# Squaring the relu of the feed-forward part on ScalarE instead of VectorE

## What was changed

The step `sq`, which multiplies a relu tile by itself and writes it to `hid`, moves from VectorE's walk of the plan to ScalarE's, where it is a Square activation. In the plan it stands right after the `relu` step of the same tile, as before, and its waits are the same. The relu keeps its own wait for the square of two tiles earlier, and nothing else is touched.

```diff
@@ block.scalar
                     if i >= 2:
                         act.wait_ge(S["sq"], i - 1)
                     act.activation(rr[:, i % 2, 0:N], main[a["m"] % 3][:, 0:N], AF.Relu).then_inc(S["mact"], 1)
+                elif kind == "sq":
+                    N = a["N"]
+                    act.wait_ge(*at("relu", key))
+                    if key[1] == 0 and a["c"] % 2 == 0:
+                        act.wait_ge(*at("xsil", (key[0] + 1, a["c"] // 2)))
+                    r = relu_of[key] % 2
+                    act.activation(hid[:, a["c"], 0:N], rr[:, r, 0:N], AF.Square).then_inc(S["sq"], 1)
@@ block.vector
-                elif kind == "sq":
-                    N, i = a["N"], a["m"]
-                    dve.wait_ge(*at("relu", key))
-                    if key[1] == 0 and a["c"] % 2 == 0:
-                        dve.wait_ge(*at("xsil", (key[0] + 1, a["c"] // 2)))
-                    r = relu_of[key] % 2
-                    dve.tensor_tensor(hid[:, a["c"], 0:N], rr[:, r, 0:N], rr[:, r, 0:N], ALU.mult).then_inc(S["sq"], 1)
```

## The computation

```python
def layer(x, ...):
    h = rmsnorm(x, g1)
    proj = h @ w_in                       # u, v, bgate, cgate, hb, z, xbc, dt
    ...                                   # three token mixers: ya, yb, yc
    x = x + jnp.concatenate([ya, yb, yc], axis=-1) @ w_out
    f = jnp.square(jax.nn.relu(rmsnorm(x, g2) @ w_ff1))   # 1024 -> 4096
    x = x + f @ w_ff2                                     # 4096 -> 1024
```

## The kernel as it stood

| what | value |
|---|---|
| time, median of 3 runs | 3510.26 us (3506.59 to 3757.49) |
| the profiled execution's own time | 3540.86 us |
| its span (slowest core, core 6) | 3539.3 us |
| spans of the 8 cores | 3478.1 to 3539.3 us |
| TensorE matmul busy | 3163.7 us (89%) |
| VectorE busy | 1890.5 us (53%) |
| ScalarE busy | 1338.9 us (38%) |
| GpSimd busy | 605.0 us (17%) |
| chain that ended last | TensorE 67%, DMA 13%, VectorE 8%, issue 6%, ScalarE 5% |

### One profiled run, no edit

The page is one execution under the profiler, slowest core; times in us unless marked ns, Lnnn a source line. Parts: engine busy times, 40 slices in busy tenths (PEclk is TensorE's granted clock), DMA queues, the critical chain, the costliest instruction groups (busy, mean ns, idle before and its releaser), DMA issues.

```text
span 3539.3 us, 58741 instructions; the slowest of 8 cores (3478.1 to 3539.3 us)
## 1 busy us (share of the span) xinstructions
PE 3163.7 (89%) x17711; PEld 1680.3 (47%) x17924; DVE 1890.5 (53%) x3764; ACT 1338.9 (38%) x2723; POOL 605.0 (17%) x1140
## 2 busy tenths in 40 slices
PE   4386889999997999999899799999999999999988
PEld 2153444444454555444455455444455555544445
DVE  3344455555554555556556456465655456657543
ACT  3241434343334353434244343434343434444322
POOL 2022111111121111111111112111112111111111
PEclk8589999998899999999999999999999999999999
DMA  9789988766898778676799678776699755556575
GB/s 214 140 205 227 234 210 216 194 176 193 214 222 209 198 207 213 195 195 187 208 224 215 207 209 214 194 204 175 198 235 238 203 178 178 166 160 200 168 218 168
DMA packets 196095, 708.82 MB, mean 200 GB/s; under 512 B 24784, under 2 KB 34768, under 8 KB 191056
## 3 DMA queue, kind: packets, MB, share of 16 engines
q0 software_dynamic: 149376, 611.00, 66.2%
q1 hardware_dynamic: 46416, 94.05, 9.3%
HBM read 756.93 MB, written 130.74 MB: 251 GB/s over the span
## 4 chain that ended last, share of the span: by engine, by line
PE 67%; DMA 13%; DVE 8%; issue 6%; ACT 5%; DVEq 0%; ACTq 0%; POOL 0%; SPq 0%; POOLq 0%
PE main L682 28%; PE main L717 22%; PE main L709 7%; DMA crow_t<-crow 3%; PE main L695 2%; DMA ring<-w 2%; ACT rr L889 2%; DMA wb<-ring 2%; PE psC L728 2%; DMA wb<-w 2%; DVE h L1063 1%; PE main L688 1%; DMA ring<-wb 1%; DMA crow<-rowsb 1%; DVE crow_t L1103 1%
## 5 line engine op out<-in xcount | busy, mean ns | idle before, releaser
L682 PE MATMUL main<-h,ring 128*128 128x384 bf16 (+1 forms) x7604 | 1518.0, 357 | 60.0 <-DMA ring<-wb 35.8
L682 PEld LDWEIGHTS main<-h,ring 128*128 128x128 bf16 x7680 | 763.0, 100 | 742.8 <-issue 144.4
L717 PE MATMUL main<-hid,ring 128*128 128x384 bf16 (+1 forms) x5065 | 1015.0, 352 | 43.7 <-DVE hid L1194 24.2
L552 POOL DMA_DIRECT2D ring<-wb x900 | 482.7, 537 | 2728.9 <-PE main L682 1290.6
L717 PEld LDWEIGHTS main<-hid,ring 128*128 128x128 bf16 x5120 | 500.2, 99 | 472.2 <-issue 95.3
L889 ACT ACTIVATE rr<-main 128x384 bf16<-128x384 f32 (+1 forms) x640 | 336.5, 532 | 725.9 <-PE main L682 702.8
L1194 DVE TENSOR_TENSOR hid<-rr 128x384 bf16<-128x384 bf16 (+1 forms) x640 | 243.7, 382 | 685.0 <-ACT rr L889 683.7
L1200 DVE TENSOR_TENSOR xT<-xT,main 128x384 f32<-128x384 f32 (+1 forms) x320 | 193.8, 606 | 446.2 <-PE main L717 446.1
L1010 DVE SCALAR_TENSOR_TENSOR hid<-xe,cvt,hid 128x256 f32<-128x256 bf16 (+2 forms) x576 | 296.0, 589 | 34.8 <-ACT hid L854 34.7
L899 ACT ACTIVATE sqb<-xT 128x384 bf16<-128x384 f32 (+1 forms) x360 | 191.0, 559 | 325.6 <-DVE xT L1207 303.2
L1063 DVE SCALAR_TENSOR_TENSOR h<-xT,cvt,rstd 128x384 bf16<-128x384 f32 (+1 forms) x320 | 194.2, 664 | 8.7 <-ACT rstd L908 8.7
(11 more groups left out here) (141 smaller groups left out, 2554.6 us busy)
## 6 DMA issues: line engine op xcount, KB each, us to landing
ring<-wb POOLq DMA_DIRECT2D x900, 528.0 KB, 5.6
wb<-w POOLq DMA_DIRECT2D x148, 528.0 KB, 9.4
crow_t<-crow SPq DMA_DIRECT2D x68, 512.0 KB, 6.7
ring<-w POOLq DMA_DIRECT2D x40, 528.0 KB, 22.9
wb<-ring POOLq DMA_DIRECT2D x40, 528.0 KB, 22.1
xe<-ssm SPq DMA_DIRECT2D x36, 256.0 KB, 5.2
oss<-xe SPq DMA_DIRECT2D x36, 256.0 KB, 5.6
xT<-x SPq DMA_DIRECT2D x3, 1536.0 KB, 14.9
```

Of the source, the lines that this page charges most:

```text
L552: pool.dma_start(out=ring[:, s, :], in_=src).then_inc(W[s], 16)
L682: i = pe.matmul(out[:, 0:N], lhsT=ring[:, w % NS, c:c + 128], rhs=src[:, k, 0:N], start=(k == 0), stop=(k == 7))
L717: i = pe.matmul(out[:, 0:N], lhsT=ring[:, w % NS, k * 128:k * 128 + 128], rhs=hid[:, k, 0:N], start=(k == 0), stop=(k == 15))
```

## Expected

The prediction took TensorE to bound the kernel, busy for 89% of the span. Its terms, +27 us for att, 18 us back for hid and +8 us for the mixer, summed to +17 us, near 3527 us; forecast 3525 us, range 3488 to 3580 us.

## Measured

New time over old: 0.9889, so faster.

The changed kernel takes 3468.33 and 3470.96 us in its two undisturbed runs, against about 3509 us before: the ratio is 0.9889, with a 95% interval of 0.986 to 0.9918. (In two other runs the four cores of one die had a granted clock near 0.83; the ratio leaves those out.)

The account below looks back on a forecast made before the run.

Parts of the forecast that it names:

- TensorE bounds the kernel and ScalarE can keep the pace alone: Feed-forward up jobs: TensorE busy 89% of the span; ScalarE's relu, gap and square take 1.1 of 1.30 us per job.
- A later att costs 27 us: Start of each pass: three squares ahead of dtt make att some 1.5 us later in 16 to 20 passes, +27 us.
- The wait for hid gives 18 us back: Last square, formerly behind the mixer's products on VectorE, follows its relu at once on ScalarE; 18 of 24.2 us back.
- The mixer in the second half costs 8 us: Second up half: a mixer tile's exponential, copies and norm between ScalarE's relus, nearly covered by TensorE's mixer work, +8 us.
- The way to the other side, 3485 us: ScalarE's slack absorbs the early squares, att hardly later; hid waits vanish, VectorE's freed time shortens the mixer's chain: about 3485 us.

## Review

### Why the prediction was wrong

**The main cause of the result.** The kernel became 1.1% faster because VectorE no longer waits for each relu at the head of its queue. Before, it spent 687.0 us idle in front of squares whose relu was not ready. In part of that time mixer steps behind them had their operands, and those steps, and the steps of ScalarE that need their results, then made TensorE wait. With the squares on ScalarE but VectorE still waiting for each relu, and executing nothing there, the ratio to the kernel before is 1.0015: the whole gain is gone. With VectorE executing as much as before but not waiting, it is 0.9923, and for the change itself 0.9889. With all squares on VectorE and only placed one slot later in its order (all but the last of a half), it is 0.9762, although VectorE is still idle for 533.3 us in front of them. The Trainium skill, "DVE: scalar operands, raw-bit mode, write accounting and state across instructions", section 5, calls the queue of the DVE one in-order queue; the timeline of before agrees, with 1.69 us idle in front of a square while the next product could have run.

**TensorE bounds the kernel and ScalarE can keep the pace alone: right.** TensorE is busy for 90% of the span after the change. Square takes 523 ns at 384 and 630 ns at 512 columns (forecast from other squares: 517 and 623 ns). In the steady up jobs ScalarE had only some 0.2 us idle per pair of jobs, and TensorE waited only 1.6 us in all for a relu.

**A later att costs 27 us: right mechanism, mis-sized.** At the start of a pass TensorE waits for att, which VectorE makes from ScalarE's dtt, and three squares now stand ahead of dtt on ScalarE. The wait rose from 43.9 to 56.1 us, by 12.2 us. Two things hid in it. The squares ahead of dtt cost 19.7 us in 16 waits (1.2 us each), which is what the wait rose by when VectorE's queue kept its waits (63.6 us). And 7.5 us of that came back, because the step that makes att had itself stood behind the fourth relu in VectorE's queue; this term was not in the forecast. Two other runs give nearly the same sizes: 21.8 us for the squares (the wait is 34.3 us with those three back on VectorE) and 9.3 us for the queue (34.6 us with all squares one slot later). The forecast took 1.5 us for each of 16 to 20 passes; the waits for att are 16 (the other four passes wait for am at this place, 9.9 us before and 10.9 us after), and the 0.30 us of idle time that it was read from stood in a first pass of a layer, where ScalarE has a table load more (one of 1.28 us, at 959.65 us on that core).

**The wait for hid gives 18 us back: right in size.** It went from 24.9 to 7.8 us, by 17.1 us. The forecast saw that the last square stood behind the mixer's products, but took it as a gain of the move to ScalarE. With all squares on VectorE, one slot later except the last, the wait was 1.1 us: it was the same fault of order, and needed no move.

**The mixer in the second half costs 8 us: wrong, and this step turned the sign.** It was sized by ScalarE's extra load alone. The waits of TensorE for the mixer's steps fell instead (decT from 14.0 to 5.5 us, yc from 20.2 to 13.7 us, and from 74.5 to 60.7 us the place where one matmul waits for xdtd of VectorE and for btok, a copy of ScalarE), 28.8 us less in all where the forecast had 8 us more. With the forecast's own figures for att and hid, this alone gives 20 us less instead of 17 us more. What the runs show in place of this step is the wait in VectorE's queue. With VectorE waiting for each relu again, and executing no square, the whole gain went, though not in the same rows: decT 7.2 us, yc 17.5 us, but the wait for btok 83.0 us instead of 60.7. That copy stands on ScalarE behind a step that waits for VectorE's product crow_t, and ScalarE's idle time there was 293.2 us before, 173.1 us after and 249.4 us with those waits back. The fall of the decT wait is the part that follows VectorE's load: 11.5 us with the products executed but no waits for the relu, and 13.8 us with all squares on VectorE one slot later.

Whether a product waits in VectorE's queue was not asked: the row with VectorE idle for some 684 us in front of the squares, all of it for the relu, stood on the page. Idle time of an engine that is not the bottleneck is not free when work for the bottleneck stands ready behind it in the queue.

**The way to the other side, 3485 us: right direction, for another reason.** It wanted att hardly later and named VectorE's freed time. Att did come later (12.2 us), and the freed time is at most the smaller part: the executed products alone are worth 0.34% of the time (0.9923 against 0.9889, whose intervals overlap), the waits alone 1.26% (1.0015 against 0.9889).

**What ScalarE's squares cost.** With VectorE's queue as it was, waits and products, the kernel with the squares on ScalarE is 1.0102 times the time before. So the move itself is a loss of about 1%, as the forecast had it in kind, and the freed queue of VectorE is worth 2.1%. The forecast missed this second and larger part. With only the first three squares of each first half back on VectorE, ahead of dtt, the kernel takes 3445.6 us (0.9784).

**What stays open.** The kernel with three squares back on VectorE is about 37 us faster than the change. How these split between the shorter wait (21.8 us), the granted clock and the loads was not separated. Nor is the 0.34% of the executed products clear of the noise.

### What to carry to other kernels

Look at what stands behind a waiting instruction in its engine's queue, not only at the engine's busy time: here the 687 us that VectorE stood idle for relus were partly no reserve but a block, and a sign of it was a step such as `cbT`, which waited only 0.2 us in all for its own matmul. Place a step that consumes a result just made one slot later in the order, behind what is already ready; that brought 2.4% here without moving any work, against 1.1% for moving it to another engine. And when an engine gets more work, look for the small steps that TensorE waits for and put nothing ahead of them.

### What the runs showed of the hardware

Longer waits of TensorE went with a lower granted clock behind them. After waits for att of mostly 2.7 to 3.8 us the granted clock in the following 8 us was below 1.00 in 18 of 19 passes (changed kernel), and after waits of mostly 1.2 to 2.3 us in 7 of 19 (first three squares on VectorE). This is a count over passes and no rule for one: in the second kernel, behind waits of 2.01 us, it was 0.57 in two passes and 1.00 in two others. At 0.57 TensorE got through 30 matmuls of mixed shape in 7.90 us, at 1.00 through 50 in 7.84 us. The Trainium skill, "TensorE: Matmul & The Clock Gate", Part 1, says that a clock gate sets TensorE to 1.2 or 2.4 GHz by how busy it has been. The traces agree in the two levels: the granted clock is 0.50 in the window behind the first wait for att (6.96 us) of the kernel before, and 1.00 in six of the later ones.

Square cost no table load on ScalarE: in the changed kernel it ran between Relu, Silu, Exp and Ln with the same 85 loads as before (40 for Silu, 20 for Gelu, 20 and 4 for Exp, one at the start), each 1283 ns.
